# Meta tokens and first tile of a hybrid encoder layer, processed together or one after the other

**Trace summary.** How to read it: one execution, slowest core, us unless ns; L and a number is a source line. 1 busy time by engine, 2 the same in 40 slices (tenths; PEclk the granted TensorE clock), 3 DMA queues, 4 the chain that set the end, 5 groups by cost and what they waited for, 6 DMA issues and landing times.

```text
span 2997.8 us, 42174 instructions; the slowest of 8 cores (2952.1 to 2997.8 us)
## 1 busy us (share of the span) xinstructions
PE 2397.5 (80%) x11008; PEld 1008.7 (34%) x11008; DVE 1794.1 (60%) x2516; ACT 1484.1 (50%) x2919; POOL 253.7 (8%) x490
## 2 busy tenths in 40 slices
PE   0055549989988997898889997888988889788795
PEld 0021214434433443334333442334423344233342
DVE  2226417887786777557854786446844478321785
ACT  0024205552666266625576367744577545677151
POOL 2111101201000100010000100000000010000100
PEclk9996779999989998999899998899989999799898
DMA  9999883455434543454345553454534445233442
GB/s 158 148 227 175 138 156 110 145 164 182 156 108 143 188 154 108 125 199 138 106 132 139 187 165 94 118 154 148 169 96 118 128 166 169 64 90 88 169 141 78
DMA packets 131825, 422.71 MB, mean 141 GB/s; under 512 B 16000, under 2 KB 23424, under 8 KB 130736
## 3 DMA queue, kind: packets, MB, share of 16 engines
q1 hardware_dynamic: 103904, 303.87, 33.9%
q0 software_dynamic: 20320, 94.94, 14.9%
q10 hardware_dynamic: 7376, 21.19, 2.4%
HBM read 401.43 MB, written 77.92 MB: 160 GB/s over the span
## 4 chain that ended last, share of the span: by engine, by line
PE 45%; DVE 19%; DMA 15%; issue 11%; ACT 6%; another core or an unknown queue 2%; POOL 1%; DVEq 1%; SPq 0%; ACTq 0%; POOLq 0%
PE ps L312 17%; DVE sb_cc L988 7%; PE ps L523 7%; PE ps L422 7%; PE ps L440 6%; DMA sb_kslot<-kvv 5%; DMA sb_wslot<-wtb 5%; DVE sb_cc L991 4%; PE ps L480 3%; ACT sb_pt L669 3%; PE ps L507 3%; DMA sb_xr<-x 2%; DMA res<-sb_xr 2%; DVE sb_rec L924 2%
## 5 line engine op out<-in xcount | busy, mean ns | idle before, releaser
L669 ACT ACTIVATE sb_pt<-ps 128x512 bf16<-128x512 f32 (+5 forms) x1224 | 678.0, 561 | 247.4 <-PE ps L422 196.1
L507 PE MATMUL ps<-sb_hTh,sb_wslot 128*128 128x512 bf16 x2816 | 618.0, 381 | 1.6 <-DVE sb_hTh L980 1.2
L523 PE MATMUL ps<-sb_wslot,sb_arena 128*128 128x512 bf16 x1408 | 519.3, 401 | 118.9 <-DVE sb_cc L991 89.6
L312 PE MATMUL ps<-sb_hTx,sb_wslot 128*128 128x512 bf16 (+2 forms) x1872 | 416.8, 372 | 116.9 <-DMA sb_wslot<-wtb 73.4
L924 DVE RECIPROCAL sb_rec<-ps 64x512 f32<-64x512 f32 (+1 forms) x72 | 217.0, 3014 | 406.4 <-PE ps L440 404.4
L422 PE MATMUL ps<-sb_qa,sb_kslot 96*128 96x512 bf16 x896 | 361.5, 404 | 67.9 <-DMA sb_kslot<-kvv 45.3
L507 PEld LDWEIGHTS ps<-sb_hTh,sb_wslot 128*128 128x128 bf16 x2816 | 274.5, 98 | 336.3 <-issue 16.0
L440 PE MATMUL ps<-sb_pt,sb_kslot 128*128 128x512 bf16 x896 | 355.1, 396 | 0.0
L714 ACT ACTIVATE sb_cc<-ps,sb_consts 128x512 f32<-128x512 f32 x352 | 273.3, 776 | 142.0 <-DVE sb_arena L1005 102.1
L312 PEld LDWEIGHTS ps<-sb_hTx,sb_wslot 128*128 128x128 bf16 (+1 forms) x1872 | 174.0, 102 | 336.6 <-issue 163.2
L991 DVE SCALAR_TENSOR_TENSOR sb_cc<-ps,sb_consts,sb_cc 128x510 f32<-128x510 f32 x352 | 263.4, 748 | 38.4 <-DVE sb_cc L988 2.3
(11 more groups left out here) (103 smaller groups left out, 2323.0 us busy)
## 6 DMA issues: line engine op xcount, KB each, us to landing
sb_wslot<-wtb SPq DMA_DIRECT2D x454, 512.0 KB, 4.1
wtb<-wts POOLq DMA_DIRECT2D x54, 512.0 KB, 29.8
sb_kslot<-kvv SPq DMA_DIRECT2D x96, 256.0 KB, 4.9
sb_kslot<-kvk SPq DMA_DIRECT2D x96, 192.0 KB, 3.6
sb_xr<-x ACTq DMA_DIRECT2D x32, 512.0 KB, 6.9
res<-sb_xr POOLq DMA_DIRECT2D x32, 512.0 KB, 5.6
sb_htm<-res POOLq DMA_DIRECT2D x32, 512.0 KB, 7.3
out<-sb_htm POOLq DMA_DIRECT2D x32, 512.0 KB, 4.5
```

Of the source, the lines that this page charges most:

```text
L312: ins = pe.matmul(ps[b][0:lhsT(i).shape[1], 0:Tt], lhsT=lhsT(i), rhs=rhs(i), start=i == 0, stop=i == n - 1)
L507: ins = pe.matmul(ps[b][:, :], lhsT=wu[:, kc * 256 + br * 128:kc * 256 + (br + 1) * 128], rhs=hTh[:, kc * T:(kc + 1) * T], start=kc == 0, ...
L523: ins = pe.matmul(ps[b][:, :], lhsT=arena[:, kc * T + s * 128:kc * T + (s + 1) * 128], rhs=wd[kc // 4][:, (kc % 4) * 512:(kc % 4 + 1) * 51 ...
L669: act.activation(out=p[0:M, n0:Tt], in_=ps[2 + k % 2][0:M, n0:Tt], func=AF.Exp, scale=ATTN_SCALE).then_inc(*S.up("act_exped", sig))
```

**Starting point.**

| | us |
|---|---|
| three timed runs | 3011.19, 3140.60, 3153.34 (median 3140.60) |
| the profiled execution, its own time | 2999.33 |
| its span (slowest core, core 5) | 2997.8 |
| spans of the 8 cores | 2952.1 to 2997.8 |
| granted TensorE clock of the cores, mean | 0.919 to 0.929 |

**Reference program.**

```python
h = layer_norm(concat([meta, x]))                       # 4112 x 1024, f32
z = h @ w_in                                            # 512 + 384 + 256 + 32 + 2048 columns
v_pool, c_q, c_kv, k_rope, g_logit = split(z)
# pooling: trailing means over 2/4/8/16 tokens minus the token, 128x128 map per group, scale
y_pool = (pool(v_pool) @ pool_w) * pool_scale @ p_pool
# attention: 8 heads, q from rms_norm(c_q), k and v from rms_norm(c_kv), rope on 32 columns,
# chunk-causal mask: a query sees all keys up to the end of its own chunk of 64 (meta: the 16 meta keys)
y_mla = attention(c_q, c_kv, k_rope) @ p_mla
g = sigmoid(g_logit + b_gate)
t = (g[0] * y_pool + g[1] * y_mla) @ w_out
h = layer_norm(ALPHA * h + t)
a = h @ w_up                                            # 2 x 2816 columns
f = (silu(conv3(gate half of a)) * conv3(up half of a)) @ w_down
out = layer_norm(ALPHA * h + f)[16:]                    # conv3: causal, depthwise, width 3
```

**Modification.** The meta tokens and tile 0 go through front1, mean_squares, front2 and merge in one pass: within each weight unit every group runs once for the meta columns and once for the tile's (`for j in both(j0)`), and the unit is loaded once. Meta attention becomes one batch: eight score matmuls into one bank, one exp, eight value matmuls, one reciprocal. Meta gets small buffers of its own, laid over the key/value slots and hTm. The rows of tile 0 and the meta rows are loaded straight into htm and a meta buffer, normalized there and never stored to and reloaded from DRAM; ScalarE's queue loads them first, then the constants, rope tables and the first two row blocks of tile 1. `front1` and `xT`:

```diff
+        def both(j):
+            return (-1, 0) if j == 0 else (j,)
+            def xT(j, kc):
+                return own(j, hTm, hTx)[:, kc * step(j):kc * step(j) + size(j)[0]]
-                    w = unit((j, "w", u))
+                    w = unit((j0, "w", u))
                     for n, ci in enumerate(pair):
+                        for j in both(j0):
...
+            def meta_attention():
+                b = bank(("p", -1))
+                for h in range(8):
+                    ins = pe.matmul(ps[b][0:NMETA, h * NMETA:(h + 1) * NMETA], lhsT=kmeta[0:96, h * NMETA:(h + 1) * NMETA],
+                                    rhs=mqa[0:96, h * NMETA:(h + 1) * NMETA], start=True, stop=True)
```

Slots, order and banks:

```diff
-NK = 2
+NK = 3
-    weight = [1.0 if first <= n < last else 0.0 for n in range(len(dense))]
+    weight = [(3.0 if 440 <= n < 444 else 1.0) if first <= n < last else 0.0 for n in range(len(dense))]
...
-                pe.wait_ge(*S.at(("landed", key)))
+                pe.wait_ge(*S.at(("landedk" if key[1] == "kv" else "landed", key)))
...
                 elif kind == "past":
+                    if blk == 0:
+                        pe.wait_ge(*S.at(("landed", ukey)))
...
-                banks.span(0, 8)
+                banks.start(0, 8, 2 if i == 0 and NT > 1 else 0)
...
-            for j in (-1, 0):
-                banks.span(2, 8)
-                front1(j)
-                mean_squares(j)
-                front2(j)
-                attention(j)
-                merge(j)
-                if j < 0:
-                    transposes(j, "l1", hbn)
+            banks.start(0, 8, 0)
+            front1(0)
+            mean_squares(0)
+            front2(0)
+            banks.start(4, 8, 4)
+            meta_attention()
+            attention(0)
+            meta_values()
+            banks.start(2, 8, 2)
+            merge(0)
...
-                banks.span(2, 8)
+                banks.start(2, 8, 2)
                 if i + 1 < NT:
                     merge(i + 1)
```

`start(lo, hi, i)` sets the span and the next bank. ScalarE's queue at the start, and its x loads, which go from its order in the periods to GpSimd's:

```diff
+            act.dma_start(out=hmeta[0:NMETA, :], in_=meta_d).then_inc(*S.dma("x_in", ("xin", -1, 0)))
+            for s in range(4):
+                act.dma_start(out=htm[s][:, :], in_=x_d[s * 128:(s + 1) * 128, :]).then_inc(*S.dma(f"x_in{s}", ("xin", 0, s)))
             act.dma_start(out=consts[:], in_=consts_d).then_inc(*S.dma("consts_in", ("landed", "consts")))
-            load_x(-1, 0)
             load_rope(-1)
-            load_x(0, 1)
+            load_rope(0)
+            if NT > 1:
+                for s in range(2):
+                    act.dma_start(out=xr[s][:, :], in_=x_d[T + s * 128:T + (s + 1) * 128, :]).then_inc(
+                        *S.dma(f"x_in{4 + s}", ("xin", 1, s)))
...
-                        if tok[1] >= 2:
-                            load_x(i + 2, tok[1])
```

GpSimd's queue, with ten casts in flight where there were six:

```diff
-            cast_weights(0, 4)
+            cast_weights(0, 10)
             pool.wait_ge(*S.at(("half", 1)))
-            input_norm(-1, 0)
-            load_residual(-1, 0)
+            inverse_deviation(-1, "in", 0)
             for s in range(4):
-                cast_weights(4 + 5 * s, 9 + 5 * s)
-                input_norm(0, s)
-            mixer_norm(-1)
-            for s in range(4):
-                load_residual(0, s)
-            cast_weights(24, 32)
+                inverse_deviation(0, "in", s)
+            cast_weights(10, 34)
+            if NT > 1:
+                input_norm(1, 0)
+                input_norm(1, 1)
+            cast_weights(34, 46)
             if NT > 1:
                 store_keys(0)
-                for s in range(4):
-                    input_norm(1, s)
-                    cast_weights(32 + 4 * s, 36 + 4 * s)
-                cast_weights(48, 58)
+                load_x(1, 2)
+                load_x(1, 3)
+                input_norm(1, 2)
+                input_norm(1, 3)
+            cast_weights(46, 58)
+            mixer_norm(-1)
             mixer_norm(0)
+            if NT > 2:
+                load_x(2, 0)
+                load_x(2, 1)
...
                     for s in range(4):
                         input_norm(i + 2, s)
+                        if s in (1, 2):
+                            load_x(i + 2, s + 1)
+                        elif s == 3 and i + 3 < NT:
+                            load_x(i + 3, 0)
                 for s in range(4):
                     output_norm(i, s)
+                    if s == 0 and i + 3 < NT:
+                        load_x(i + 3, 1)
```

More of the change, by code:

```diff
@@ L219, in build_once @@
         vmeta = sb("vmeta", [128, 1024], BF16)
-        halo = [sb(f"halo{i}", [128, 2 * NFC * 2], F32) for i in range(2)]
+        halo1 = sb("halo1", [128, 2 * NFC * 2], F32)
         hadd = sb("hadd", [128, 2 * NFC * 2], F32)
@@ new lines, in meta_values @@
+            def meta_values():
+                pe.wait_ge(*S.at(("vn", -1, 0)))
+                pe.wait_ge(*S.at(("one", 1)))
+                pe.wait_ge(*S.at(("p", -1)))
+                b = bank(("onorm", -1, 1))
+                for h in range(8):
+                    ins = pe.matmul(ps[b][:, h * NMETA:(h + 1) * NMETA], lhsT=vmeta[0:NMETA, h * 128:(h + 1) * 128],
+                                    rhs=mpt[0:NMETA, h * NMETA:(h + 1) * NMETA], start=True, stop=True)
+                ins.then_inc(*S.up("pe_valued", ("pv", -1)))
+                BK[("pv", -1)] = b
@@ new lines, in merge @@
+                    for j in both(j0):
+                        Tt, NS, R = size(j)
+                        for s in range(NS):
+                            b = bank(("res1", j, s, half))
+                            for kc in range(8):
+                                if half == 0 and s == 0:
+                                    pe.wait_ge(*S.at(("mg", j, kc)))
+                                mg = mmg[:, kc * NMETA:(kc + 1) * NMETA] if j < 0 else arena[:, (8 + kc) * T + s * 128:(8 + kc) * T + s * 128 + R]
+                                ins = pe.matmul(ps[b][0:R, :], lhsT=mg, rhs=wo[kc // 4][:, (kc % 4) * 512:(kc % 4 + 1) * 512],
+                                                start=kc == 0, stop=kc == 7)
+                            ins.then_inc(*S.up("pe_mixed", ("wo", j, s, half)))
+                            BK[("wo", j, s, half)] = b
@@ new lines, in latent_norm @@
+            def latent_norm(j0):
+                for q, n, c0, gcol in ((0, 3, 0, C_QG), (1, 2, 3, C_KG)):
+                    for j in both(j0):
+                        Tt, w = size(j)[0], step(j)
+                        dve.wait_ge(*S.at(("rms", j, q)))
+                        for ci in range(n):
+                            dve.scalar_tensor_tensor(out=own(j, mcn, cn)[:, (c0 + ci) * w:(c0 + ci) * w + Tt],
+                                                     in0=own(j, mca, ca)[c0 + ci][:, 0:Tt], scalar=cst(gcol + ci),
+                                                     in1=own(j, msq, sq)[q][:, 0:Tt], op0=ALU.mult, op1=ALU.mult).then_inc(
+                                *S.up("dve_latent", ("cn", j, c0 + ci)))
@@ L971, in residual_l1, with mixer_norm @@
+                for s in range(4):
+                    mixer_norm(j0, s)
+            def mixer_norm(j, s):
+                center(j, "l1", s, hrow(j, s), 2)
+                spread(j, "l1", s, hrow(j, s), 2, hnorm(j, "l1", s), "dve_hb", ("hb", "l1", j, s))
             def residual_l1(j):
```

712 lines of the change are left out of this document (380 added, 332 removed).

**Predicted.** The front was taken as bound by DMA engines full of weight casts, the later stages by TensorE. From 2999.3 us, 38 for the front and 77 for the stages gave 2884 us; own range 2845 to 2925, stated range 2810 to 2995.

**Outcome.** Faster: a run takes 5.9% less time than it did.

The changed kernel takes 2832.5 us (2829.7 to 2844.8 in four runs). In some executions the cores of one half of the chip, sometimes of both, ran at a lower granted clock and some per cent longer; the ratios leave these out, and every profiled execution was free of it. Beside it the kernel before took 3011.2 to 3153.3; the ratio is 0.941, with an interval from 0.936 to 0.946: faster by 6%. Its profiled execution took 2829.7 us, against 2999.3 of the kernel before: 169.7 us less. The forecast was 2884, a gain of 115 us.

The account below looks back on a forecast made before the run.

Parts of the forecast that it names:

- step 2: Front, ScalarE's queue: constants, now behind meta rows and four x rows, land at 62 us; bounds 20 and 66.
- Step 3: Front: GpSimd issues cast 10 only at 90 us, after VectorE's statistics; a 28 us hole, about 25 less with early constants.
- Step 6: Front's end: last cast at 379 us, units trickling 20 us apart, last gates and output projection after it, period 0 at 412.
- The rule on packets: Front: engines change queues only at packet boundaries, giving 40 us per unit beside casts; trace's 20 preferred; otherwise front 9 us later.
- Keys and values, 38 - 5: Stages: third key/value slot and scores waiting for keys alone take 38 of 45.3 us off; 5 charged for ScalarE's exp.
- x rows, 20: Stages: x rows loaded early by GpSimd, with denser attention, save TensorE 20 us at the down-projection; bounds 0 and 28.
- Merge at bank 2, 12: Stages: merge starts at an empty bank, two groups run ahead, saving 12 of 25.8 us; bounds 0 and 20.
- Up- to down-projection, 5: Seven periods: wait of 77.2 us for VectorE mostly moves to the scores, saving 5 us; bounds 0 and 8.
- A: Rival, front: GpSimd's queue order hurts less, constants early, units passing; front at 355 to 370, 2834 us; chance 0.17.
- B: Rival, front: it gives nothing, the hole and x-row wait being longer; period 0 at 450, 2922 us; chance 0.13.
- C: Rival, stages: ScalarE's exps and VectorE's convolution lag take over, 25 us gained instead of 77, 2936 us; chance 0.17.
- D: Rival, stages: x rows on GpSimd's queue come late in every period, slower at 3109 us; chance 0.05.

Follow-up runs that it names:

- e9: Changed kernel with two key/value slots instead of all, and TensorE waiting for keys and values, not keys alone: 2890.7 us, ratio 0.963.
- e4: Changed kernel with the x rows of the periods (tiles 2 on) issued by ScalarE again instead of GpSimd: 2858.5 us, ratio 0.957.
- e7: Changed kernel with bank turns carried on as before, no fixed first bank at merge and up-projections: 2852.2 us, ratio 0.955.
- e13: Changed kernel with 24 front unit loads issued a second time, into unread memory, TensorE waiting for both: 2889.9 us, ratio 0.968.
- e1: Changed kernel with the constants first on ScalarE's queue, ahead of meta and x rows: 2834.6 us, ratio 0.948.
- e8: Changed kernel with the edits of e1 and e6 together: 2845.7 us, ratio 0.949.
- e6: Changed kernel with rows of the bf16 weight copies padded by 64 elements, so casts go in short packets: 2837.6 us, ratio 0.949.
- e3: Changed kernel with two key/value slots instead of all, still waiting for keys alone: 2846.8 us, ratio 0.952.
- e11: Changed kernel with x rows 2 and 3 of tile 1 loaded by ScalarE instead of GpSimd behind cast 45: 2815.2 us, ratio 0.943.
- e12: Changed kernel with the edits of e6 and e11 together: 2764.3 us, ratio 0.934.
- e14: e12 with the casts spread in GpSimd's queue, so norms and key/value stores come after fewer casts: 2755.5 us, ratio 0.922.

**Why the prediction was right, and where it was not.**

The time fell into the stated range while both halves of the sum were too low. The undone parts account for the gain, one at a time. By the rest, e9 costs 66 us, e4 33 and e7 25: 124 together, where the stages gained 116; by the mean rest 50, 38 and 23, that is 110 where they gained 108. They were not undone in one kernel together. The front gained 54, and e13 puts the removed loads at 59.

- **Front, +54 where 38 stood.** The order of its waits was right: GpSimd idle to 54 and its casts from 79.5 (90 forecast), the wait for sb_xr 59 us (80) ending at 288 (299), period 0 at 397 (412). The missized step is 2: the constants landed at 52 us, not 62, and from there on each date is 10 to 15 us ahead of mine. How much of the 15 is owed to that is not settled, as e1 shows that constants still earlier carry nothing to the end. Step 3's remark that the hole would shrink by 25 us with early constants is true of GpSimd (cast 10 went at 55.5 in e1) and worth nothing to the end, as e1 and e8 show. What the list lacks is a term for the removed loads: it follows the casts, has the head ends of tile 0 start near 183 "whatever TensorE does", and counts no wait for units ahead of the merge. The trace has 55 us of them, with a unit 99.6 us on its way in the median (issues of 100 to 300 us), and e13 shows that with twice the loads the same waits hold cast 34 back by 89 us (257.6 against 169.0). Step 6 had units trickling 20 us apart until after the last cast; in the trace TensorE waits for them until 346 and until 360 (32 us in all) and no more.
- **The rule on packets.** The profile has 99.6 us for a unit beside packets of 32768 bytes and 27.7 beside packets of 4096. The Trainium skill, DMA: Bandwidth & Descriptors, section SWDGE vs HWDGE vs iDMA, says that an engine changes queue at packet boundaries. I set the rule aside since it gave 40 us where a row had 20. By e6 the trace agrees with it, and it should have had more weight.
- **Keys and values, 38 - 5.** The wait of 45.3 went whole. The wait for exps rose by 4.4 us (20.4 to 24.8), the size that was charged, but not for the reason given: with two slots again it is 25.5 (e3), with the bank turns carried on 17.9 (e7). So the fixed turns raised it and the third slot did not. The term was worth more than its waits: 66 us of the rest by e9, 50 in the mean of the cores.
- **x rows, 20.** TensorE's wait fell by 24.4 us; worth 29 us of the time by e4. The denser attention at tokens 440 to 443, counted with it, was not undone in a run of its own.
- **Merge at bank 2, 12: the term that missed.** The wait for half 1's results at the merge went from 25.8 to 23.3. The groups that run ahead are pooling maps of one matmul each, as the merge of period 0 shows:

```profile
609.61 0.59 PE L351 MATMUL ps<-sb_pmin,sb_poolw 128*128 128x512 bf16 x2
613.45 1.18 PE L351 MATMUL ps<-sb_pmin,sb_poolw 128*128 128x512 bf16 x2 [3.25 <-DVE sb_htm L1136]
```

Two of them take 0.59 us, and the wait there was 3.68 before and is 3.25 now. The term took two groups for half of the wait; they are about a tenth of it.

- **Up- to down-projection, 5.** The wait moves to the scores, as said, and 8.9 us go; in the last period 7.8 (8 forecast). Some 7 us come back as waits for exps, see above.
- **The clock, no term at all.** The sum had waits only, with 2 us of clock. 33 us of the 116 are busy time of TensorE at a higher granted clock. In the mean of the cores it is 30 of 108. That is the largest gap in the working: each wait taken away here gave back more than its length, but why, the runs do not tell. It also takes the 116 just above the stages' upper bound of 115. (By the bounds of the single terms these two bounds should have been 16 and 112, not 25 and 115.)
- **The rivals.** A (2834) is nearest in time, but by chance and not for its reason: it had period 0 at 355 to 370 and 77 us from the stages, and it was 397 and 116; early constants, e1, gave nothing, and the x rows were held by the casts. B had period 0 at 450 and no gain in the front, which gave 54 us. C named exps and convolution; the one rose by 4 us, the other fell. D, x rows late on GpSimd's queue, did not happen: they land in 7.0 us in the stages and VectorE waits 3.5 us for them in all. The Trainium skill, SBUF — State Buffer, section SBUF: two separate sides, has the mechanism, VectorE keeping GpSimd from writing the descriptors of its DMAs; a delay of its kind is not to be seen in these waits.

**What to carry to other kernels.**

While bulk DMAs run, look at their packets: a contiguous copy may go in long ones, and then small loads on the other queues pass slowly beside them; here a padded row took a weight unit from 99.6 us to 27.7. It does not help what stands behind the casts in their own queue (52.6 us instead of 53.5). In a queue served in order, put work that others wait for ahead of the bulk, not behind it, and expect two such holds to hide each other: e11 and e6 gave the front 15 and 22 us one by one and 75 together. Before counting what runs ahead of a wait, look at how long it is: two groups of one matmul cover next to nothing. For a kernel in which TensorE is full, give the clock a term of its own in the sum; here 83 us less idle time came with 33 us less busy time on equal instructions.

**What the hardware showed that was not expected.**

With short packets on the casts but the x rows still in GpSimd's queue (e6, e8) six of eight cores ran their first 110 us and more of full TensorE work at a steady granted clock of 0.81, and two near 0.97; the changed kernel had 0.96 to 0.98 on all eight there. It does not go by dies: in e6 cores 4 and 5 had it, and 6 and 7 of the same die did not. In e6 TensorE had waited 72 us for the merge and then worked with hardly a pause; in the changed kernel it waited 62 us, and 26 and 6 us more after that; in e12, where it waited 17, the clock of period 0 was 0.96 to 0.98. In e14, which waited 16, it stands at 0.81 on core 6 in most of the stretch from 300 to 400 us, and the eight cores have 0.83 to 0.89 in the first 276 us of period 0, so a short wait is no cure. The lower clock cost e6 and e8 what the front had gained. What sets it off stays open: no run varied TensorE's work ahead of period 0 by itself.
